# x loaded features-first in rows of two chunks, weight casts in rows of 4096 numbers, and the state update beside a chunk's k

### Which function is being tuned?

```python
h = x
for i in range(2):
    xn = rmsnorm(h, norm_mix[i])
    h = h + (mlstm_mixer if i == 0 else pool_mixer)(xn, ...)
    h = h + square(relu(rmsnorm(h, norm_mlp[i]) @ w1[i])) @ w2[i]
    gate = sigmoid(rmsnorm(h, norm_ple[i]) @ ple_gate_w[i] + ple_gate_b[i])
    h = h + gate * (p[i] @ ple_w[i])
return rmsnorm(h, norm_final)

# mlstm_mixer: q, k, v, o, g = split(xn @ w_in); both directions, per chunk and head
num = einsum(q k^T * d, v) + inter * einsum(q, C)
C   = decay * C + einsum(w * v, k)
h   = rmsnorm_head(h_fwd + h_bwd) * head_norm * sigmoid(o);  return h @ w_out
```

### What does the change do?

- x for layer 0 lies in DRAM as blocks of pairs: a load brings two feature chunks in rows of 2 x 520 numbers. Its buffers are re-laid accordingly, and 4 semaphores take the place of 8.
- The DRAM scratch of the slabs has rows of 4224 numbers, of which 4096 are used; each `dcast` has a semaphore of its own for up to 20 in flight (4 before).
- The slabs q, o0 and o1 go from `cast` to `dcast`; their gain is multiplied into x in `xm`. The other staged casts begin in the first pass, and all casts are placed anew.
- In the own pass `state_step` stands right behind `J2a`, and the `G` steps are placed anew. Two chunks more (38, 39) use the earlier buffers and loading rule.

```diff
-ROW_GAIN = {"q": G_MIX0, "o0": G_MIX0, "o1": G_MIX0, "out0": G_HEAD, ...}
+ROW_GAIN = {"out0": G_HEAD, "out1": G_HEAD, "pr0": G_SCALE, "pr1": G_SCALE}
 def cast_list():
-    jobs = [("slab", k, q) for k in SLABS if k in ROW_GAIN for q in range(4)]
-    return jobs + [("pw", 0, 0), ("pw", 0, 1)]
+    jobs = [("slab", k, q) for k in ("out0", "out1") for q in range(4)] + [("pw", 0, 0), ("pw", 0, 1)]
+    return jobs + [("slab", k, q) for k in ("pr0", "pr1") for q in range(4)]
...
     def late_cast(n=1):
         state["late"] += 1
-        return dcast() if state["late"] % 3 == 0 else cast()
+        if state["late"] <= 10:
+            return cast()
+        return dcast() if state["late"] % 8 == 0 else []
...
         if n % 3 == 2 and n < 27:
             P += [("wv", n // 3)]
+        if n % 2 == 0 and 4 <= n <= 24:
+            P += cast(1)
...
         P += [("J2a", c, n), ("J2b", c, n)] + X(n + 2) + [("kvst", before)] + side.pop(0)
-        P += cast(2)
+        P += dcast(1)
     P += [("Gs", 0)]
     for f in range(8):
-        P += [("A", f)] + cast(1) + dcast(f % 2)
+        P += [("A", f)] + dcast(f % 2)
...
         for idx, c in enumerate(groups[j]):
-            P += [("J2a", c, n)]
-            if j > 1 and idx == 1:
-                P += [("Gc", j - 1)]
+            P += [("J2a", c, n)] + state_step()
             if j > 1 and idx == 2:
-                P += [("Gt", j - 1)]
-            if j > 1 and idx == 3:
+                P += [("Gb", j - 1)]
                 ready += groups[j - 1]
                 P += weigh()
             P += [("J2b", c, n)] + X(n + 2) + [("kvst", before)]
-            if j > 1 and idx == 2:
-                P += [("Gb", j - 1)]
-            P += state_step() + cast(1 if j < 3 else 0) + dcast(1 if (4 * j + idx) % 3 == 0 else 0)
+            if j > 1 and idx < 2:
+                P += [("Gc" if idx == 0 else "Gt", j - 1)]
+            P += dcast(1 if (4 * j + idx) % 3 == 0 else 0)
...
-        out += [("OB", c), ("HN", 0, c)] + cast(c % 2)
+        out += [("OB", c), ("HN", 0, c)] + cast(1)
...
-    xT = din("xT", [128, 8, TOK])
+    xT = din("xT", [NBLK, 4, 128, 2 * TW])
-    wscr = nc.dram_tensor("wscr", [NSLAB + 2, 128, 4096], BF16, kind="Internal").ap()
+    wscr = nc.dram_tensor("wscr", [NSLAB + 2, 128, 4224], BF16, kind="Internal").ap()[:, :, 0:4096]
-        dcast_out = [ticks("dcast_out%d" % i, 16) for i in range(4)]
+        dcast_out = [ticks("dcast_out%d" % i, 16) for i in range(20)]
...
-                pool.tensor_copy(xnM[c][:, 0:T], xs_buf(i, c)[:, 0:T]).then_inc(pool_sb.tick(("xm", i, c)))
+                pool.wait_ge(*const_in[0].at("vecs"))
+                pool.tensor_scalar(xnM[c][:, 0:T], xs_buf(i, c)[:, 0:T], vecs[:, G_MIX0, c:c + 1], None, ALU.mult).then_inc(pool_sb.tick(("xm", i, c)))
...
-                if n == 38:
+                if n == 40:
                     sp.wait_ge(*psum_full.at(("A", 7)))
...
-                sp.dma_start(out=xs_buf(i, c)[:, 0:T], in_=xT[:, c, i * 512:i * 512 + T]).then_inc(xs_in[c].tick(("xs", i, c)), 16)
+                sp.dma_start(out=xs_pair(i, c // 2), in_=xT[i, c // 2]).then_inc(xs_in[c // 2].tick(("xs", i, c), ("xs", i, c + 1)), 16)
...
-                sp.dma_start(out=xr_buf(i, m)[:, 0:T], in_=xT[:, m, i * 512:i * 512 + T]).then_inc(xr_in[m].tick(("xr", i, m)), 16)
+                sp.dma_start(out=xr_pair(i, m // 2), in_=xT[i, m // 2]).then_inc(xr_in[m // 2].tick(("xr", i, m), ("xr", i, m + 1)), 16)
```

More of the change, by code:

```diff
@@ L37 @@
 SLAB_NO = {k: i for i, k in enumerate(SLABS + ["po0", "po1"])}
-ROW_GAIN = {"q": G_MIX0, "o0": G_MIX0, "o1": G_MIX0, "out0": G_HEAD, "out1": G_HEAD, "pr0": G_SCALE, "pr1": G_SCALE}
+ROW_GAIN = {"out0": G_HEAD, "out1": G_HEAD, "pr0": G_SCALE, "pr1": G_SCALE}
 class Ticks:
@@ L193, in plan @@
     c3, c2, c1, c0 = groups[last]
-    P += [("J2a", c3, n)] + state_step() + X(n + 2) + [("kvst", before)] + cast(1) + dcast(1)
-    P += [("J2a", c2, n + 1), ("Gc", last - 1)] + state_step() + [("J2b", c3, n)] + X(n + 3) + cast(1) + dcast(1)
-    P += [("J2a", c1, n + 2), ("Gt", last - 1)] + state_step() + [("J2b", c2, n + 1), ("J2a", c0, n + 3), ("Gs", last), ("Gb", last - 1)]
+    P += [("J2a", c3, n)] + state_step() + X(n + 2) + [("kvst", before), ("Gc", last - 1)] + dcast(1)
+    P += [("J2a", c2, n + 1)] + state_step() + [("J2b", c3, n)] + X(n + 3) + [("Gt", last - 1)] + dcast(1)
+    P += [("J2a", c1, n + 2)] + state_step() + [("J2b", c2, n + 1), ("J2a", c0, n + 3), ("Gs", last), ("Gb", last - 1)]
     ready += groups[last - 1]
-    P += [("J2b", c1, n + 2)] + weigh() + [("Gc", last), ("J2b", c0, n + 3)] + state_step()
+    P += weigh() + [("J2b", c1, n + 2), ("Gc", last)] + state_step() + [("J2b", c0, n + 3)]
     P += [("Gt", last), ("mixinit",)] + [("xr", 0, m) for m in range(8)]
@@ L201, in plan @@
     ready += groups[last]
-    tail += [[("wm", 0)] + state_step() + weigh(), cast(1), state_step() + [("S", 0), ("wm", 1)], state_step(), [("K", 1)] + state_step(), state_step()]
+    tail += [[("wm", 0)] + state_step() + weigh(), [], state_step() + [("S", 0), ("wm", 1)], state_step(), [("K", 1)] + state_step(), state_step()]
     while ready or weighted:
@@ L427, in build @@
         c_in = [ticks("c_in%d" % i, 16) for i in range(2)]
-        xs_in = [ticks("xs_in%d" % i, 16) for i in range(8)]
-        xr_in = [ticks("xr_in%d" % i, 16) for i in range(8)]
+        xs_in = [ticks("xs_in%d" % i, 16) for i in range(4)]
+        xr_in = [ticks("xr_in%d" % i, 16) for i in range(4)]
         p_in = ticks("p_in", 16)
@@ L587, in build @@
         h1_off = top[0] - 32 * 1056
-        xrs = [at_off(h1_off + 2112 * i, TW, F32) for i in range(8)]
-        xst = [at_off(h1_off + 1056 * (20 + 2 * i), TW, F32) for i in range(6)]
+        xrs2 = [at_off(h1_off + 4160 * i, 2 * TW, F32) for i in range(4)]
+        xst2 = [at_off(h1_off + 1056 * 20 + 4160 * i, 2 * TW, F32) for i in range(3)]
         sacc = sb(TW, F32)
@@ L653, in build, with xs_pair, xr_pair @@
         order_X = list(range(NOWN, NCH)) + [c for g in own_groups() for c in g]
+        def xs_pair(i, k):
+            if i == 0:
+                return at_off(mix_off + 16384 + 4160 * k, 2 * TW, F32)
+            return at_off(xs_off, 2 * TW, F32) if k == 0 else xst2[k - 1]
+        def xr_pair(i, k):
+            return hbuf[:, 2 * k:2 * k + 2, :].rearrange("p c t -> p (c t)") if i == 0 and k >= 2 else xrs2[k]
         def xs_buf(i, c):
-            if i == 0:
-                return hL[1][:, c, :]
-            return xs[c] if c < 2 else xst[c - 2]
+            return xs_pair(i, c // 2)[:, (c % 2) * TW:(c % 2 + 1) * TW]
         def xr_buf(i, m):
-            return hbuf[:, m, :] if i == 0 and m >= 4 else xrs[m]
+            return xr_pair(i, m // 2)[:, (m % 2) * TW:(m % 2 + 1) * TW]
         def xf_slot(n):
@@ L664, in xf_slot @@
                 return n % 3
-            return n % 2 if n < 38 else (0, 1, 3)[n % 3]
+            return n % 2 if n < 38 else (0, 1, 3)[(n - 38) % 3]
         def xTs_of(n):
@@ L1699, in wout @@
                 dve.wait_ge(*psum_full.at(("wout", i, m)))
-                dve.wait_ge(*xr_in[m].at(("xr", i, m)))
+                dve.wait_ge(*xr_in[m // 2].at(("xr", i, m)))
                 if i > 0:
@@ L1853, in dcast @@
                 key = DCASTS[n]
-                if n >= 4:
-                    pool.wait_ge(*dcast_out[n % 4].at(("dcast", n - 4)))
-                pool.dma_start(out=wscr[SLAB_NO[key]], in_=wslab[SLAB_NO[key]]).then_inc(dcast_out[n % 4].tick(("dcast", n)), 16)
+                if n >= 20:
+                    pool.wait_ge(*dcast_out[n % 20].at(("dcast", n - 20)))
+                pool.dma_start(out=wscr[SLAB_NO[key]], in_=wslab[SLAB_NO[key]]).then_inc(dcast_out[n % 20].tick(("dcast", n)), 16)
             def cast_one(k):
@@ L1887, in xm @@
                 T = width(i)
-                pool.wait_ge(*xs_in[c].at(("xs", i, c)))
+                pool.wait_ge(*xs_in[c // 2].at(("xs", i, c)))
                 if i == 0:
@@ L2035, in X @@
                     x_load(n + 3)
-                elif n + 2 >= NOTH and n + 2 < 38:
+                elif n + 2 >= NOTH and n + 2 < 40:
                     x_load(n + 2)
-                if n + 3 >= 38:
+                if n + 3 >= 40:
                     x_load(n + 3)
@@ L2054, in slab_load @@
                     m = DCASTS.index(key)
-                    sp.wait_ge(*dcast_out[m % 4].at(("dcast", m)))
+                    sp.wait_ge(*dcast_out[m % 20].at(("dcast", m)))
                 else:
@@ L2069, in xl @@
             def xl(i, c):
-                T = width(i)
+                if c % 2 == 1:
+                    return
                 if i == 0:
@@ L2078, in xl @@
                     else:
-                        sp.wait_ge(*pool_sb.at(("xm", i - 1, c)))
+                        sp.wait_ge(*pool_sb.at(("xm", i - 1, 1)))
                 elif i == 1:
@@ L2085, in xl @@
                     sp.wait_ge(*psum_full.at(("w2", 0, i - 2, 7)))
```

(8 more changed lines are left out.)

### Where does the old version spend its time?

How to read it: one execution, slowest core, us unless ns; L and a number is a source line. 1 busy time by engine, 2 the same in 40 slices (tenths; PEclk the granted TensorE clock), 3 DMA queues, 4 the chain that set the end, 5 groups by cost and what they waited for, 6 DMA issues and landing times.

```text
span 3684.8 us, 62462 instructions; the slowest of 8 cores (3623.5 to 3684.8 us)
## 1 busy us (share of the span) xinstructions
PE 3193.4 (87%) x17391; PEld 1596.9 (43%) x17713; DVE 1640.9 (45%) x3067; ACT 1277.7 (35%) x2543; POOL 857.3 (23%) x832
## 2 busy tenths in 40 slices
PE   6957755787888989899998989899999999999997
PEld 4424323343343434444444457544444444444443
DVE  3525436244243544445343443335363544545354
ACT  6324434222323333242424332324252423324242
POOL 3523012323122232313122231211121221211111
PEclk9988877898999999999999999999999999999998
DMA  7899674989887374646455374544553535364542
GB/s 231 195 207 194 145 120 115 191 181 190 169 189 197 137 191 152 178 156 186 163 164 179 130 211 152 180 178 161 174 181 138 190 136 201 132 201 150 174 163 92
DMA packets 150890, 623.89 MB, mean 169 GB/s; under 512 B 18288, under 2 KB 25840, under 8 KB 102768
## 3 DMA queue, kind: packets, MB, share of 16 engines
q1 hardware_dynamic: 106768, 499.97, 44.1%
q0 software_dynamic: 8384, 62.92, 10.8%
q10 hardware_dynamic: 35424, 56.99, 4.8%
HBM read 597.60 MB, written 101.91 MB: 190 GB/s over the span
## 4 chain that ended last, share of the span: by engine, by line
PE 67%; DMA 12%; DVE 6%; issue 5%; ACT 4%; SPq 2%; ACTq 1%; another core or an unknown queue 1%; POOL 1%; DVEq 0%; POOLq 0%
PE ps L741 48%; PE ps L785 9%; DMA sb<-wscr 6%; PE ps L743 4%; DMA sb<-x 2%; PE ps L859 1%; DMA cscr<-sb 1%; SPq L2086 1%; DMA hscr<-sb 1%; PE ps L959 1%; DVE sb L1743 1%; DVE sb L1689 1%; PE ps L960 1%; ACT sb L1280 1%; ACT sb L1138 1%
## 5 line engine op out<-in xcount | busy, mean ns | idle before, releaser
L741 PE MATMUL ps<-sb 128*128 128x512 bf16 x9899 | 2268.1, 385 | 163.4 <-DMA sb<-wscr 77.6
L741 PEld LDWEIGHTS ps<-sb 128*128 128x128 bf16 x10140 | 989.1, 99 | 1337.3 <-issue 238.4
L1715 DVE TENSOR_SCALAR sb<-ps 128x512 f32<-128x512 f32 (+1 forms) x512 | 350.1, 690 | 630.1 <-PE ps L741 574.8
L1306 ACT ACTIVATE sb<-sb 128x512 f32<-128x512 f32 (+2 forms) x343 | 211.4, 618 | 910.5 <-DVE sb L1731 629.9
L785 PE MATMUL ps<-sb 128*128 128x512 bf16 (+1 forms) x2538 | 505.3, 351 | 13.4 <-DVE sb L1729 3.5
L1348 ACT ACTIVATE sb<-sb 128x512 bf16<-128x512 f32 (+1 forms) x512 | 318.8, 629 | 529.3 <-DVE sb L1715 525.8
L1936 POOL TENSOR_TENSOR sb<-sb 128x512 f32<-128x512 f32 (+2 forms) x196 | 246.8, 1259 | 517.5 <-ACT sb L1306 514.9
L785 PEld LDWEIGHTS ps<-sb 128*128 128x128 bf16 x2608 | 227.2, 101 | 268.4 <-issue 52.6
L1729 DVE TENSOR_TENSOR sb<-ps,sb 128x512 f32<-128x512 f32 (+1 forms) x128 | 88.6, 692 | 519.5 <-PE ps L741 434.0
L1694 DVE TENSOR_SCALAR sb<-sb 128x512 bf16<-128x512 f32 (+2 forms) x328 | 217.0, 662 | 36.7 <-DMA sb<-hscr 8.2
L1134 ACT ACTIVATE sb<-ps,sb 128x512 bf16<-128x512 f32 (+1 forms) x197 | 133.0, 684 | 233.2 <-PE ps L785 218.6
(11 more groups left out here) (185 smaller groups left out, 2527.0 us busy)
## 6 DMA issues: line engine op xcount, KB each, us to landing
sb<-wscr SPq DMA_DIRECT2D x364, 1024.0 KB, 5.5
wscr<-wslab POOLq DMA_DIRECT2D x38, 1024.0 KB, 18.5
sb<-x SPq DMA_DIRECT2D x64, 512.0 KB, 5.6
sb<-xT SPq DMA_DIRECT2D x112, 256.0 KB, 14.9
sb<-hscr SPq DMA_DIRECT2D x64, 256.0 KB, 7.2
out<-sb SPq DMA_DIRECT2D x64, 256.0 KB, 5.1
sb<-wslab POOLq DMA_DIRECT2D x28, 512.0 KB, 10.8
hscr<-sb ACTq DMA_DIRECT2D x56, 256.0 KB, 16.2
```

The lines of the kernel that those rows point to most:

```text
L741: return pe.matmul(PS[0:M, b, 0:T], lhsT=lhsT, rhs=rhs[:, 0:T], start=start, stop=stop)
L1306: act.activation(sqt[c % 2][:, 0:T], src, AF.Square).then_inc(act_sb.tick(("sq",) + key + (c,)))
L1715: dve.tensor_scalar(wide(rt[n % 2], T), of(key), 0.0, None, ALU.max).then_inc(dve_free.tick(key))
```

### What were the times without the change?

| | |
|---|---|
| time, 2 runs | 3706.53 and 3931.82 us (median 3819.18) |
| profiled execution | 3686.7 us, span 3684.8 us (slowest of 8 cores, others from 3623.5) |
| busy share of the span | PE 87%, VectorE (DVE) 45%, ScalarE (ACT) 35%, GpSimd (POOL) 23% |
| granted TensorE clock, mean | 0.943 to 0.951 by core |
| 200 to 300 us | PE busy 52.66 us of 100, clock 0.75, DMA share 0.95 |
| 500 to 600 us | PE busy 56.45 us of 100, clock 0.81, DMA share 0.68 |
| 700 to 800 us | PE busy 67.39 us of 100, clock 0.88, DMA share 0.94 |
| 1200 to 1300 us | PE busy 94.40 us of 100, clock 0.98, DMA share 0.40 |
| chain that ended last | PE 67%, DMA 12%, DVE 6%, issue 5%, ACT 4% |

### What did the forecast say?

TensorE (87% busy) was taken as the bound, except in the first 1100 us, with waits and DMA engines near full. 60+10+5-20, given as about 50 us off 3706 us, made 3655 us, range 3575 to 3735 us.

### Did it help?

The edit saved 5.8% of the run time.

The kernel after takes 3490.46 us (median of 11 executions) against 3708.51 us before (median of 10): a ratio of 0.9422, 95% interval 0.9387 to 0.9457. That is 218 us faster. The profiled execution took 3508.39 us with a span of 3506.5 us; its cores lie between 3453.0 and 3506.5 us (before: 3623.5 to 3684.8 us). Ratios leave out executions in which one half of the chip ran at a lower clock, or which took over 1.5% longer than the fastest of their kernel, medians do not; so the experiments on x in single chunks with the old layout and on x in pairs alone rest on two of four executions each, and the second has no interval.

A forecast was written before the change was run, and what follows sets the result against it.

The forecast's parts named there:

- the pairs of x rows only halve packets: Layer 0 x loads, landing in 17.9 us: pairing rows halves their packets, counted as 0 to 5 us gained.
- after 1100 us little changes: Rest of the kernel after its first 1100 us: little change expected; the change was taken to act before that.
- between which other loads can slip in: Cast transfers, first 1100 us: padding gives 128 rows of 8 KB, letting other loads between; x, slab and k waits fall 60 us.
- The prediction's 60 us for the waits behind these transfers: TensorE waits, first 1100 us: x falls by half (34 us), slabs by a third (15 us), k by half (11 us).
- The state update beside k, counted at 5 us: Moving the state update beside k shortens GpSimd's and VectorE's queues little: 5 us gained.
- 20 us back: First 31 chunks: more casts run beside them, DMA already at 0.75 to 0.86, gain moves onto each block's x: 20 us lost.
- 10 us for the slabs q and o as cast transfers: GpSimd's queue: 6.3 MB less, some 35 us at 180 GB/s, spread over a partly waiting stage; counted as 10 us gained.
- The strongest way to the other side: Early stage: 8 KB rows occupy DMA longer, starving first chunks' x loads; 80 us longer, 3785 us; slower had chance 0.11.

### Why was the prediction wrong?

The prediction said 3655 us, between 3575 and 3735 us, and the kernel took 3490.46 us. The direction was right, the size was a quarter of the true one (50 against 218 us), and the range missed. The main cause of the gain is a part to which the prediction gave almost nothing: the new layout in DRAM of the features-first x, worth 0.034 of the kernel's time where it is undone alone in the new kernel, and 0.029 where it is the only change to the old one, about half of the 0.058 in all. Four other parts, undone alone, cost 0.007 to 0.022 each. TensorE's busy time is nearly the same in both kernels (3193.4 and 3185.9 us); what shrank are its waits.

- **The step that failed: that the pairs of x rows only halve packets, "I count 0 to 5 us", and that "after 1100 us little changes".** With x loaded in the old way and all else new, the kernel went from a ratio of 0.942 to 0.976, some 125 us; with x in pairs as the only change, the old kernel went from 3685 us to about 3580 us. Some 47 us of the gain lie behind the first whole block, from about 970 us on in the old kernel. The prediction looked at the packets. What costs is the layout: single chunks in rows of 2 KB, stored close together, gave the full gain (0.9422), with as many packets as before. In one turn between two blocks, rows 131,328 bytes apart kept the DMA engines at a share of 0.91 to 1.01 for 169 to 246 GB/s, rows close together needed 0.83 to 0.87 for 261 to 273 GB/s. It could have been asked of the trace before: in such a turn TensorE was busy 37 of 50 us on the slowest core with the DMA share at 0.95, and slabs beside the x loads took 23.1 us to land. The mean over 500 us (DMA share 0.50 to 0.58) hid it, and the wait bore the slabs' name: 77.6 us for slabs in the whole run, 33.5 us of them after 1100 us.
- **Padded scratch rows, "between which other loads can slip in": other loads did land sooner, size about right.** The cast transfers went from 32 packets of 32 KB to 128 of 8 KB each (the prediction worked out about 25 before). Put back alone in the new kernel, the joined rows cost 0.022, about 80 us, and padded alone in the old kernel they gained 0.011, about 40 us. The prediction's 60 us for the waits behind these transfers lies between. But the waits it named fell for other reasons too, and not as it split them: up to 1100 us those for slabs fell by 42 us (15 us foreseen), that for k by 22 us (11 us foreseen), and those for x by 15 us instead of 34 us.
- **The state update beside k, counted at 5 us: mis-sized.** With the old order alone the pass over the core's own chunks took 45 us longer, and the kernel 0.016, about 60 us. The prediction looked at the length of two engines' queues; the runs show the order of steps, in many waits of TensorE for VectorE. The longest of them in the old kernel, 28.9 us, stands beside a store of a state to DRAM that took 48.38 us, and the prediction has no term for it.
- **The placement of the late casts was not costed at all.** The old rule, with one cast transfer in three steps instead of one in eight, cost 0.015, about 55 us, in the two stages after the first mixer.
- **"20 us back" for the first pass: right in sign, too low.** With staged casts beside it the fold started at 181.0 us instead of 150.8 us, 30 us later. TensorE's waits for x in that pass grew from 29.5 to 53.4 us. The early casts were not undone by themselves, so that they are the cause is not shown.
- **10 us for the slabs q and o as cast transfers: not shown.** GpSimd's queue did move 6.3 MB less, as counted (62.92 and 56.63 MB). But with padding, order, late casts and the load of chunk 38 undone together a gain of 0.024 was left, and the pairs of x alone gave 0.029, so nothing is seen of this term, the early casts or the 20 semaphores.
- **The strongest way to the other side** (8 KB rows make the cast transfers occupy the DMA engines longer, and the early stage grows by 80 us) did not occur: the queue's share of the DMA engines was 10.6% joined and 10.4% padded for equal bytes, and the first pass grew by 30 us.

The prediction's terms, 60 + 10 + 5 - 20, are 55 us and not 50, which changes nothing, and the DMA engines that it called near full in the first 1100 us were busy about 80% of them (36.2, 35.8 and 8.1% by queue). The measured parts do not add up either: four of them undone one at a time cost 0.059, together 0.034. That the one load of x behind the wait of 31.9 us (chunk 38) mattered was tried and not confirmed: with its old rule the own pass was no longer than with the new one (236 against 243 us).

### What carries over to other kernels?

Look at the addresses of a load, not at its packets alone: compare GB/s at a DMA share near 1 in a window of 50 us around each kind of load, on more than one core, and lay a tile's 128 rows close together in DRAM if it is slow. A wait named after one transfer may be owed to others in flight beside it. When several parts of a change relieve the same engines, undo them one by one and together, as neither alone gives their worth.

### What did the runs show of the hardware?

- With 16 loads of 2 KB rows 131,328 bytes apart in 50 us, beside slabs and stores, the eight cores moved 169 to 246 GB/s at a DMA share of 0.91 to 1.01; with rows 2080 bytes apart 261 to 273 GB/s at 0.83 to 0.87. The Trainium skill (DMA: Bandwidth & Descriptors, Latency and other measured facts) tells of slow copies between DRAM tensors where rows lie a large power of two apart, and advises to pad by a few KiB or to lay tiles out contiguously. In its table a pitch of 512 KiB is still near full rate (207 GB/s of 214), for rows of 16 KiB. Here loads with a pitch of 128 KiB and 256 bytes, with short rows, are already slow; for this kernel the measurement decides, and the contiguous layout cured it. Why these addresses are slow, and which smaller pitch would do, no run here shows.
- A cast transfer from DRAM to DRAM over joined rows went in 32 packets of 32 KB, over padded rows in 128 of 8 KB, at the same cost for the DMA engines (10.6% and 10.4% of the span).
- Stores suffer with the loads: the stores of a block's result took 13.3 us to land beside the spread rows and 7.2 us beside the pairs in one turn; in the median of the whole run 19.3 us with spread rows and 7.8 us with the same rows close together.
